# Hybrid decoder layer: convolution taps, low weight halves and W products issued at other places in the plan

## The diff under test

The convolutions of heads 1 to 3 change place. Before, the four taps of a key or query half stood in one block right after the fourth projection piece of that half, and value taps went one by one behind the pieces that follow the value part. Now all three parts have one tap behind each of the eight pieces that begin with the part's fifth, and the SiLU after the ninth. The subtraction for a low weight half is a plan step of its own ("low"); ahead of a projection or side group it goes before the group's fourth piece, while the copy of the high half keeps its place before the first. The W products ("nw") of a head go ahead of the last filler of the inverse's levels instead of behind it. Head 0's key and query convolutions keep their form.

```diff
@@ -116,6 +116,7 @@
+LOW_BEHIND = 4
@@ -185,12 +186,17 @@
     def value_part(h, rest):
 
-        taps = [("tap", h, t, j) for t in range(2) for j in range(4)]
+        taps = [("tap", h, 2, t, j) for t in range(2) for j in range(4)]
         return [*part_of(h, 2), *[[*u, tap] for u, tap in zip(rest, taps)], [("silu", h, 2)], *rest[len(taps):]]
 
     def head(h, rest):
 
-        return [*part_of(h, 1), *part_of(h, 0, [("silu", h, 1)]), [("silu", h, 0)], *value_part(h, rest)]
+        units = [[("proj", h, part, t, s)] for part in (1, 0, 2) for t in range(2) for s in range(4)] + [list(u) for u in rest]
+        for p, part in enumerate((1, 0, 2)):
+            for i in range(8):
+                units[8 * p + 4 + i].append(("tap", h, part, i // 4, i % 4))
+            units[8 * p + 12].append(("silu", h, part))
+        return units
@@ -253,12 +259,14 @@
             if s == NLEV - 1 and more:
-                steps += [*keys_scaled(after)[0], 1.5, *keys_scaled(after)[1], 1.5]
+                steps += [*keys_scaled(after)[0], 1.5, *keys_scaled(after)[1], *pair("nw", h), 1.5]
+            elif s == NLEV - 1:
+                steps += [1.5, *pair("nw", h), 1.5]
             else:
                 steps += [1.5, 1.5]
...
-        steps += [*pair("nw", h), 1]
+        steps += [1]
@@ -351,16 +359,29 @@ def with_splits(plan):
     groups = group_order(plan)
-    steps, seen, done = [], set(), {e[1] for e in plan if e[0] == "split"}
+    steps, seen, used, late = [], set(), 0, []
+    done = {e[1] for e in plan if e[0] == "split"}
     for e in plan:
         g = group_of(e)
-        if g and g not in seen:
-            seen.add(g)
-            for ahead in groups[len(seen):len(seen) + 1]:
-                if ahead not in done and ahead not in ("mk", "mv"):
-                    steps.append(("split", ahead))
-                    done.add(ahead)
+        if g:
+            used += 1
+            if g not in seen:
+                seen.add(g)
+                used = 1
+                for ahead in groups[len(seen):len(seen) + 1]:
+                    if ahead not in done and ahead not in ("mk", "mv"):
+                        steps.append(("split", ahead))
+                        done.add(ahead)
+                        late = [("low", ahead)]
+                        if e[0] not in ("proj", "side"):
+                            steps += late
+                            late = []
+            if used == LOW_BEHIND:
+                steps += late
+                late = []
         steps.append(e)
+        if e[0] == "split":
+            steps.append(("low", e[1]))
     return steps
@@ -1244,9 +1265,9 @@ (VectorE)
-                elif k == "split":
+                elif k == "low":
                     name = e[1]
-                    dve.wait_ge(weights_hi_ready, order[e])
+                    dve.wait_ge(weights_hi_ready, order["split", e[1]])
@@ -1395,12 +1416,14 @@ (VectorE)
                 elif k == "tap":
-                    h, t, j = e[1:]
+                    h, part, t, j = e[1:]
                     if j == 0:
-                        dve.wait_ge(*released(("proj", h, 2, t)))
-                        if t == 0 and h:
-                            dve.wait_ge(*filled(("tok", h - 1, 1, 2)))
-                    conv_tap(h, 2, t, j)
+                        dve.wait_ge(*released(("proj", h, part, t)))
+                        if t == 0 and part == 0 and h > 1:
+                            dve.wait_ge(*filled(("O", h - 2, NB - 1)))
+                        if t == 0 and part and h:
+                            dve.wait_ge(*filled(("At", h - 1, 1) if part == 1 else ("tok", h - 1, 1, 2)))
+                    conv_tap(h, part, t, j)
```

More of the change, by code:

```diff
@@ L328, in make_plan @@
     assert plan.index(("At", DNH - 1, 1)) < plan.index(("reach", 7))
-    assert all(plan.index(("At", h - 1, 1)) < plan.index(("conv", h, 1, 0)) for h in range(1, DNH))
+    assert all(plan.index(("At", h - 1, 1)) < plan.index(("tap", h, 1, 0, 0)) for h in range(1, DNH))
     assert all(plan.index(("silu", h, 1)) < plan.index(("tok", h, 0, 1)) for h in range(DNH))
```

## The computation

```python
h = x @ w_in[l]
(q_a, k_a, v_a, z_a, b_a, a_a, q_s, ckv, z_s, q_i, k_i, w_i, q_m, z_m) = jnp.split(h, pts, axis=-1)
# causal convolution of 4 taps along the tokens, each channel by itself, then SiLU
qkv = jax.nn.silu(_short_conv(jnp.concatenate([q_a, k_a, v_a], axis=-1), conv_w[l])).astype(f32)
qa, ka, va = [t.reshape(B_, S_, DN_HEADS, DN_HEAD_DIM) for t in jnp.split(qkv, 3, axis=-1)]
o_a = _gated_delta_rule(qa, ka, va, g, beta)

def _gated_delta_rule(q, k, v, g, beta):      # in chunks
    ...
    sol = lax.linalg.triangular_solve(m, rhs, left_side=True, lower=True)
    u, w = sol[..., :Dv], sol[..., Dv:]
    def step(state, inp):
        qg, kd, u_i, w_i, a_i, gl = inp
        v_new = u_i - jnp.einsum('bhcd,bhde->bhce', w_i, state)
        o = jnp.einsum('bhcd,bhde->bhce', qg, state) + jnp.einsum('bhcs,bhse->bhce', a_i, v_new)
        state = state * gl[..., None] + jnp.einsum('bhcd,bhce->bhde', kd, v_new)
        return state, o
```

## Where the time went without the edit

| what | value |
|---|---|
| time, median of 3 runs | 856.08 us (855.95 to 856.45) |
| profiled execution: its own time, and its span | 857.43 us, 855.6 us |
| busy share of the span: TensorE, weight load, VectorE, ScalarE, GpSimd | 89%, 73%, 58%, 54%, 17% |
| granted TensorE clock, mean over the span | 0.961 of full speed |
| chain that ended last: TensorE, VectorE, ScalarE, issue | 62%, 16%, 13%, 6% |

### One profiled run, no edit

The page is one execution under the profiler, slowest core; times in us unless marked ns, Lnnn a source line. Parts: engine busy times, 40 slices in busy tenths (PEclk is TensorE's granted clock), DMA queues, the critical chain, the costliest instruction groups (busy, mean ns, idle before and its releaser), DMA issues.

```text
span 855.6 us, 11422 instructions
## 1 busy us (share of the span) xinstructions
PE 764.7 (89%) x3996; PEld 621.1 (73%) x3996; DVE 492.4 (58%) x1068; ACT 461.6 (54%) x1045; POOL 145.9 (17%) x248
## 2 busy tenths in 40 slices
PE   6999969899997899789998899885798998998975
PEld 5888858688886789678886788663466776774764
DVE  5633868846655475554654477853556456636532
ACT  5423566789768875888768742224543333332310
POOL 0000000063011510142111420001003033302330
PEclk9999979999999999999998999997889999999998
DMA  9312110125002320023001231009201122121201
GB/s 358 101 50 75 49 38 26 37 66 140 27 26 65 86 82 25 26 77 105 25 26 62 59 124 50 25 33 311 99 1 62 39 72 87 55 60 46 74 25 49
DMA packets 56424, 60.87 MB, mean 71 GB/s; under 512 B 16048, under 2 KB 42928, under 8 KB 55984
## 3 DMA queue, kind: packets, MB, share of 16 engines
q1 hardware_dynamic: 56368, 60.15, 21.4%
HBM read 45.46 MB, written 14.68 MB: 70 GB/s over the span
## 4 chain that ended last, share of the span: by engine, by line
PE 62%; DVE 16%; ACT 13%; issue 6%; DMA 2%; SPq 1%; POOL 0%; DVEq 0%; ACTq 0%; POOLq 0%
PE bank L854 16%; PE bank L862 9%; PE bank L864 9%; PE bank L863 9%; PE bank L868 3%; ACT cst L1681 3%; PE bank L1098 2%; PE bank L1126 2%; PE bank L1018 2%; PE bank L1033 2%; PE bank L1031 2%; PE bank L1005 1%; DVE score L1301 1%; ACT ring_split L1598 1%; DVE mix_lo L1548 1%
## 5 line engine op out<-in xcount | busy, mean ns | idle before, releaser
L862 PE MATMUL bank<-x_hi,ring_split 128*128 128x512 f32 x480 | 200.4, 417 | 7.6 <-DVE x_lo L1246 7.2
L864 PE MATMUL bank<-x_hi,ring_split 128*128 128x512 f32 x480 | 190.9, 398 | 0.0
L863 PE MATMUL bank<-x_lo,ring_split 128*128 128x512 f32 x480 | 190.7, 397 | 0.0
L1681 ACT ACTIVATE cst<-score,sel 128x1024 bf16<-128x1024 f32 (+2 forms) x192 | 166.9, 874 | 24.7 <-DVE sel L1323 24.7
L862 PEld LDWEIGHTS bank<-x_hi,ring_split 128*128 128x128 f32 x480 | 92.6, 193 | 23.4 <-DVE ring_split L1254 7.9
L864 PEld LDWEIGHTS bank<-x_hi,ring_split 128*128 128x128 f32 x480 | 92.1, 192 | 20.6
L863 PEld LDWEIGHTS bank<-x_lo,ring_split 128*128 128x128 f32 x480 | 92.7, 193 | 15.3
L1598 ACT ACTIVATE arena<-bank 128x512 f32<-128x512 f32 (+1 forms) x108 | 49.7, 499 | 35.0 <-PE bank L868 10.5
L1782 ACT ACTIVATE arena<-arena,misc 128x512 f32<-128x512 f32 (+7 forms) x32 | 24.8, 775 | 80.5 <-DVE misc L1518 80.5
L1254 DVE TENSOR_TENSOR ring_split<-ring,ring_split 128x1024 fp32r<-128x1024 f32 x30 | 38.8, 1295 | 43.0 <-ACT ring_split L1598 42.9
L854 PE MATMUL bank<-w_out_hi,mix_hi 128*128 128x512 f32 x128 | 56.0, 437 | 6.7 <-DVE mix_lo L1548 4.2
(11 more groups left out here) (246 smaller groups left out, 1442.3 us busy)
## 6 DMA issues: line engine op xcount, KB each, us to landing
ring<-in_w_groups SPq DMA_DIRECT2D x30, 512.0 KB, 3.5
x_raw<-in_x_t SPq DMA_DIRECT2D x8, 512.0 KB, 9.1
side_z<-stage SPq DMA_DIRECT2D x16, 256.0 KB, 2.1
w_out_sb<-in_wout_t SPq DMA_DIRECT2D x2, 2048.0 KB, 13.0
zgT<-side_z SPq DMA_DIRECT2D x8, 512.0 KB, 3.9
qkvT<-in_x SPq DMA_DIRECT2D x8, 512.0 KB, 4.7
out_y<-arena SPq DMA_DIRECT2D x8, 512.0 KB, 2.8
ring<-in_wmem_t SPq DMA_DIRECT2D x2, 1024.0 KB, 4.7
```

The lines of the kernel that those rows point to most:

```text
L862: nc.tensor.matmul(dst, hi, xh, start=(c == 0), stop=False)
L863: nc.tensor.matmul(dst, hi, xl, start=False, stop=False)
L864: last = nc.tensor.matmul(dst, lo, xh, start=False, stop=(c == KT - 1))
L1681: sc.activation(signs[order[e] % 2][:, 0:w], score[:, score_at(b):score_at(b + 1)], ACT.Sign, scale=-1.0, bias=candidate[:, b - 2:b - 1], ...
```

## Expected

The prediction took TensorE to set the pace from 245 to 536 us, with only its idle 22.9 us to be won. 856.1 - 14 (waits won) + 4 (new waits on ScalarE) = 846.1; it predicted 846 us, range 838 to 857.

## Measured

Slower: a run takes 0.56% more time than it did.

The changed kernel takes 861.70 us (median of 13 runs, 859.96 to 863.22), the kernel before 856.45 us in 13 runs beside them: a ratio of 1.0056, 95% interval 1.0043 to 1.0069. The change makes it slower by 0.56%.

The account below looks back on a forecast made before the run.

Parts of the forecast that it names:

- What bounds the kernel there: 245 to 536 us: TensorE sets the pace, busy 268.1 of 291 us; only its idle 22.9 us can be won.
- The waits that it named: TensorE's waits, 245 to 536 us, for output adds, state copy and W products' move: 21.3 us, of which 14 would go.
- state copy: TensorE's 8.2 us wait in the three passes, one of 2.7 us in each; about 6 us expected to go.
- added outputs: TensorE's 8.7 us wait for a bank that VectorE frees by adding outputs; half, about 4 us, expected to go.
- W moves: TensorE's 4.4 us wait for ScalarE's move of the W products, expected to go wholly.
- What comes back: First projection copies wait on ScalarE for the previous part's last tap, value copies also behind a low half: 4 us lost.
- strongest way to the other side: Late last taps at six boundaries stall ScalarE some 3 us each, holding TensorE 18 us against 14: 860 us; no chance given.
- The low halves: VectorE stands 25.8 us in front of low halves; each goes up to four pieces behind its high half to end lateness.
- the sum: Whole kernel: 856.1 us minus 14 us of waits won plus 4 us taken back, 846.1 us.

## Looking back

### Why the prediction was wrong

The main cause of the slowdown: the change puts VectorE's convolution work just ahead of the copy that the scan waits for, `vnew`, which moves a block's first product out of its bank for the next one. With one tap behind each piece, the last query tap comes so late that ScalarE's next copy into the one convolution buffer has to wait for it (2.6 us in the first pass, 4.4 in the other two). VectorE waits 0.7 us for that copy in turn before its first value tap, and in the first pass the query SiLU and the selection's counts, which VectorE's update needs, come late as well. `vnew` stands behind all of this. TensorE's waits for `vnew` rose from 0.4 to 19.2 us in three passes, which outweighs the 18.1 us won elsewhere. With the four last taps of each part two behind a piece, so that they end two pieces earlier, those waits fell to 10.7 us and the time from 861.7 to 849.3 us; with the SiLUs two pieces earlier as well, to 4.6 us and 841.0 us.

- **What bounds the kernel there.** Right for the waits. The prediction said that TensorE sets the pace from 245 to 536 us and that only the 22.9 us in which it is idle are to be won. With taps and SiLUs early, TensorE was idle for 10.1 us in the stretch that answers to it (245 to 519 us), 12.8 less, but its busy time fell too, from 268.1 to 264.0 us. That part, the clock's, the bound left out.
- **The waits that it named.** It forecast that 14 of 21.3 us (state copy, added outputs, W moves) would go. More went: 18.1 us, all but 3.2 us for the outputs. For the outputs the reason, VectorE late behind low halves, is borne out: with the low halves alone put back that wait was 8.0 us again, 8.7 before. The waits for the state copy and the W moves came back in none of the runs that undid one part of the change, so which part removed them stays open.
- **What comes back.** This step failed: the 4 us taken back because ScalarE's copies would wait for last taps. ScalarE did wait, 13.1 us, but TensorE paid 18.8 us more in front of `vnew`. The prediction sized the term from ScalarE's load alone and did not follow what stands behind the copy in VectorE's order. It misread the load, too: 73.74 of 95 us and 76.55 of 97 us are 78 and 79%, not 74 to 77%. Its strongest way to the other side had late last taps at all six boundaries between parts, ScalarE stalled some 3 us at each, and TensorE held up by what stands behind it on ScalarE, 860 us. The stalls came at three of the six, from query to value (2.6 to 4.4 us); two smaller ones elsewhere came to 1.7 us together. Work behind them on ScalarE held `vnew` up in the first pass only. That 860 is so near 861.7 us is in part luck: of the 5.6 us by which the trace is longer, the waits in these passes make only 0.8, as the sum below shows.
- **The low halves.** They were counted as a gain, and as a cost only in front of value copies. With the moved taps they stand right in front of the last query tap. With the low halves alone put back the kernel took 852.8 us, 8.9 us less than the change, and TensorE's waits for `vnew` were 9.7 us. With the convolutions alone put back it took 851.1 us, 5 us less than the kernel before, so low halves and W products together do gain where no tap is hurried behind them; the two were not separated there. In that run, too, TensorE waited 13.4 us for `vnew`, mostly 3.8 us at the second such wait of each pass, behind an update that waits for counts. What makes that wait was not tried.
- **The SiLU.** Not in the sum. Behind the ninth piece the query SiLU comes after the exponentials of the decays, so its table load (1.28 us) and itself (1.06 us) stand in front of the counts that VectorE's update, and in the first pass so `vnew`, waits for. Moved later alone it gave back 2.5 us by the medians, not clear of the noise; with the SiLUs of all parts moved earlier and the taps already early, 8.4 us.
- **The clock.** Not in the sum either. In 5-us windows between 245 and 540 us, the time times the missing share of the granted clock adds up to 6.8 us before, 8.5 us after, and none with taps and SiLUs early.
- **The W products.** Put back alone they gave 858.6 us, 3.1 us less, at the edge of the noise, and no wait for their moves returned. In this company they were no gain.

The sum of the trace, after against before. TensorE's waits: up to 160 us 17.1 against 16.7, +0.4; from 160 to 245 us 6.1 against 3.7, +2.4; from 245 us to the end of the third pass 23.7 against 22.9, +0.8; behind it +0.5. The missing share of the clock over the whole span adds about 1.4: some +5.5, beside 5.6 us of span (861.2 against 855.6). Most of the +2.4 was not traced by a run of its own. With the low halves put back, two of those waits, 0.8 us together, behind a low half that stands in front of VectorE's side copies near 203 us, were not there.

### What to carry to other kernels

Where engines issue in order and share one buffer, moving work later on one engine has to be followed round the loop: who may not write until it ends, who waits for that write, and what else stands behind it in the first engine's order. Spreading work evenly is good only up to the step that hands the buffer over; the last piece before a hand-over goes early, here two pieces for 12.4 us. And before calling a wait harmless, see whether a wait of the pacing engine gets longer by it, since a long wait can also cost the clock.

### What the runs showed of the hardware

VectorE's smallest operations took four to six times as long beside GpSimd. VectorE in the second pass of the changed kernel, two operations of the update on 6 columns, whose medians are 0.23 and 0.17 us, and GpSimd at the same time:

```profile
352.52 0.92 DVE L1342 SCALAR_TENSOR_TENSOR sel<-sel,cst 128x6 uint32<-128x6 uint32 x1
353.47 0.96 DVE L1344 TENSOR_TENSOR sel<-sel 128x6 f32<-128x6 f32 x1
```

```profile
352.38 1.04 POOL L1884 TENSOR_TENSOR arena<-arena,sc 128x512 f32<-128x512 f32 x1 [0.31 <-PE bank L1064]
353.37 1.04 POOL L1879 TENSOR_TENSOR arena<-arena,hsc 128x512 f32<-128x512 f32 x1
```

Each ends with the GpSimd operation beside it (353.44 and 353.42, 354.43 and 354.41). The Trainium skill, "SBUF — State Buffer", section "SBUF: two separate sides", says that the two engines share a port pair as an exclusive lock, for which a VectorE operation with two inputs in SBUF competes with a GpSimd operation that reads SBUF, and that the other "fully blocks" for the whole instruction; these rows agree. The update took 3.1 us instead of 1.1, right in front of the low half and the last query tap. With the last taps alone two pieces earlier the same two operations took 0.92 and 0.96 us again in that pass, and the kernel was 12.4 us faster all the same, so that part of the loss does not rest on them; how much of the rest they make was not tried.

The length of a single wait did not decide here whether the clock fell to its lower level, 1.2 GHz, for a while. It fell after waits of 2.6 us in the second and third pass of the kernel with the low halves put back (granted clock 0.66 in the window of 5 us that follows or holds the wait). With the last taps alone early it fell after one of 2.25 us in the second pass (0.78) and not after one of the same length in the third. Nor did it fall after the longest wait of the kernel before in these passes, of TensorE and then the windows that hold its end and follow it:

```profile
285.76 0.49 PE L1051 MATMUL bank<-arena 128*128 128x128 f32 x2 [3.25 <-DVE oall L1230]
```

```profile
285.00:290.00 5.00, 4.24 (x25) 3.73 (x26) 1.58 (x7) 4.26 (x13) 3.49 (x12) 1.00 0.00 0
290.00:295.00 5.00, 5.00 (x30) 4.17 (x29) 2.65 (x11) 3.90 (x12) 0.55 (x1) 1.00 0.43 84
```
